# Expert 0's rows gathered transposed, in four pairs of column tiles between its first products, and ranks masked behind the transposes

## The chip, the core and the metric

The kernel runs on one core of a Trainium2 chip. The metric is the device time of one execution in microseconds, given as the median of several runs. Engines are named TensorE (PE in the rows, PEld for its weight loads), VectorE (DVE), ScalarE (ACT), GpSimd (POOL) and SyncE (SP), which issues most of the transfers.

## What is computed

The reference runs two model blocks over 512 rows of 1024 columns. The change lies in the first block's mixture of experts: 16 experts, each of which takes the 64 rows with the highest router score (its capacity).

```python
logits = einsum('bsd,de->bse', h, w_router)
aff = softmax(logits); scores = transpose(aff, (0, 2, 1))
gate, idx = top_k(scores, 64)
xin = h[bidx, idx]                       # 64 rows of 1024 for each of 16 experts
g = einsum('becd,edf->becf', xin, w_gate)
u = einsum('becd,edf->becf', xin, w_up)  # 1024 x 2048 each
eo = einsum('becf,efd->becd', silu(g) * u, w_down)
out = zeros.at[bidx, idx].add(gate[..., None] * eo)
```

`h` is the normalised row times `norm2_g`. All of it is in f32. Before it lie a recurrence, a Fourier mix and an output projection; behind it lies the second block.

## The kernel before

**Routing.** TensorE transposes the scores to `score` (16 experts x 512 rows, L807). VectorE runs eight rounds of `max` and `match_replace` (L1774, L1775), each of which sets the next eight scores to -1. Then it makes `taken` (1.0 where a score is below -0.5, L1781), a running sum of it into `rank` (L1782), and `rank` times `taken`, so that a chosen row has its place 1 to 64 and any other 0. TensorE transposes `rank` to 512 rows by 16 experts (L814), ScalarE copies that to `posT` (L1268), and `select(e)` compares one column of `posT` with the numbers 1 to 64, which makes `sel` (128 x 4 x 64), a one at (row, place). While VectorE is in its last rounds, TensorE runs three products that nobody reads (`busy(3)`, L638), started by `nearly`.

**Gather.** `gather` (L823) multiplies `sel` as stationary part with the rows `xres` (512 moving columns) over four row tiles, for the lower and the upper 512 columns into the two halves of bank 0: eight products of 64 output rows. ScalarE copies the bank to `xg`, `gathered_transposes` (L840) makes four 128x128 transposes of every second column of `xg`, and VectorE multiplies them by `norm2_g` into `xinT` (8 tiles of 128 x 64). For the experts 1 to 15 all this runs inside the expert before; for expert 0 it stands alone, ahead of its first product.

**An expert.** It has twelve units of weights, 2 MB each: eight for gate and up in turn (`m` = 0 to 7, unit `m` needs the tiles 2(m//2) and 2(m//2)+1 of `xinT`), four for down. A unit m < 8 is eight products with 64 x 512 results (L872), two column halves of the array at a time. The last product of a unit adds one to `unit_used`. Behind the eight units come the gather of the next expert, transposes of `act` (L888) and of `gsel` (L894), the four down units (L911), the transposes of `xg` and the scatter (L940).

**The stream of weights.** Nine buffers (six `wide`, three `early`) and one more, `extra`, hold units. SyncE issues the loads in order. The loads 0 to 9 of expert 0 go out ahead of the expert stage. Load 10 (a down unit) waits for one unit used, load 11 for two. From expert 1 on the wait reads

```python
n = (r + 1) * E_UNITS + m
sp.wait_ge(unit_used, i * (TURN * E_UNITS) + (B1_UNITS + n - MOE_RING + 1))
```

with `E_UNITS` 12, `B1_UNITS` 12 (units of the first part, all used by then) and `MOE_RING` 9; in the first turn `i` is 0, and `n` is 12 for expert 1's first unit.

**Banks.** PSUM has eight banks. `bank_full[b]` counts what TensorE has finished in a bank and `bank_read[b]` what has been read from it; `Jobs` counts both ahead of time (`uses`, `told`), and the expert's waits add these counts as `moe_uses` and `moe_told`.

Of the kernel before, what the change touches and what calls it, by code (L numbers as in the profile page):

```python
# [35 lines left out]
P = 128  # L36
# [98 lines left out]
def build(nc, x, cols_d, cst_d, wbd_d, w_in, dft_s, w_out, w_gate, w_up, w_down, gf_d, w_in2, relp,  # L135
          bc_d, w_glu, w_ao, w_so, w_out2, gfin_d, out, u_dram, y_dram, x_dram, l_dram):
    with ExitStack() as ctx:
# [81 lines left out]
        ones = area("ones", ends["rank"], S, parts=NE)  # L219
        logT = area("logT", ends["xinT"], P)  # L220
        assert ends["ones"] <= ends["eo"]
        gf_half = area("gf_half", ends["actT"], 512)
# [68 lines left out]
        def sem(name):  # L291
# [23 lines left out]
        soft_in, aff_ready, pos_ready = (  # L315
            sem("soft_in"), sem("aff_ready"), sem("pos_ready"))
        nearly, sel_ready, gsel_ready, tanh_ready, act_ready = (
            sem("nearly"), sem("sel_ready"), sem("gsel_ready"), sem("tanh_ready"), sem("act_ready"))
# [53 lines left out]

        jobs.uses[0] += 2
        jobs.told[0] += 2
        moe_uses, moe_told = list(jobs.uses), list(jobs.told)
# [237 lines left out]
        def _(pe):  # L613
# [195 lines left out]
            pe.wait_ge(nearly, 1)  # L809
            busy(3)  # L810
            pe.wait_ge(pos_ready, 1)
            b = start("posT")
# [31 lines left out]
            def expert(e, turn, r, final=False):  # L844
# [17 lines left out]

                bank_free(0, 0 if first else -1)
                for b in range(1, 5):
                    bank_free(b, 0)
                for m in range(KT):
                    w = arrived(m).rearrange("p (i n) -> p i n", i=2)
                    for i in range(2):
                        k = 2 * (m // 2) + i
                        for q in range(4):  # L870
                            o = 64 * (q % 2)
                            last = pe.matmul(bank[1 + 2 * (m % 2) + q // 2][o:o + 64, :], xinT[:, k, :],  # L872
                                             w[:, i, q * 512:(q + 1) * 512], start=(k == 0), stop=(k == KT - 1))
                    last.then_inc(unit_used, 1)
                    if final and m == 3:
                        for b in range(8):
                            if b not in range(1, 5):
                                bank_free(b, 0)
                        gather(added)
# [57 lines left out]
                for o, b in enumerate(SCATTER):  # L937
# [3 lines left out]
                              start=True, stop=True).then_inc(bank_full[b], 1)  # L941

            pe.wait_ge(sel_ready, 1)
            pe.wait_ge(bank_read[0], moe_uses[0] - 2)
            gather()
            pe.wait_ge(bank_read[0], moe_uses[0] - 1)
            gathered_transposes()
            expert(0, None, 0)
# [146 lines left out]
        def _(act_e):  # L1095
# [165 lines left out]
            for t in range(TT):  # L1261
# [4 lines left out]
            copy_out("scoreT", score, bank[jobs.bank("scoreT")][0:NE, :])  # L1266
            full(act_e, "posT")
            read("posT", act_e.activation(posT[:, :, 0:NE], bank[jobs.bank("posT")][:, 0:TT * NE].rearrange("p (t e) -> p t e", t=TT),  # L1268
                                          ACT.Copy))


            act_e.wait_ge(bank_full[0], moe_told[0] - 1)
            act_e.activation(xg, bank[0][:, :], ACT.Copy).then_inc(bank_read[0], 1)

# [291 lines left out]
        def _(dve):  # L1566
# [206 lines left out]
            for i in range(CAP // 8):  # L1773
# [5 lines left out]
                else:  # L1779
                    link(last)  # L1780
            link(dve.tensor_scalar(taken, score, -0.5, None, ALU.is_lt))  # L1781
            link(dve.tensor_tensor_scan(rank, ones, taken, 0.0, ALU.mult, ALU.add))  # L1782
            tt(rank, rank, taken, ALU.mult).then_inc(pos_ready, 1)
            was_read(dve, "posT")
# [20 lines left out]
            gated(0).then_inc(gsel_ready, 1)  # L1805
            dve.wait_ge(bank_full[0], moe_told[0])
            gathered()
            dve.wait_ge(gsel_ready, 1)
# [484 lines left out]
```

## Time and profile before

| what | value |
|---|---|
| median of 3 runs | 1505.63 us |
| lowest and highest | 1503.8, 1506.67 us |
| profiled execution, its own time | 1503.47 us |
| its span | 1501.5 us |
| TensorE busy | 1380.9 us, 92% |
| VectorE, ScalarE, GpSimd busy | 551.9, 323.5, 122.9 us |
| moved from and to memory | 466.86 MB, mean 311 GB/s |

The span is the time from the first to the last instruction that the profiler records; the execution's own time is 1.97 us longer. A busy TensorE is not one at its peak: products are pipelined, so that the rows of two of them overlap. How far apart they start tells more than how long each is. The expert stage takes from about 176 to about 1090 us. The granted clock of TensorE is a number from 0 to 1, where 1 is 2.4 GHz and 0.5 is 1.2 GHz.

### The profile page before, as it was taken

How to read it: one execution, taken by the hardware profiler on the slowest of the kernel's cores; microseconds unless marked ns; L12 is line 12 of the kernel's file. 1: busy time of each engine (PE TensorE's matmuls, PEld its weight loads, DVE VectorE, ACT ScalarE, POOL GpSimd, SP SyncE). 2: the span in 40 equal slices, each digit the busy share in tenths (PEclk: the TensorE clock that was granted, in tenths of full speed). 3: DMA queues.
4: the chain of work that ended last, by engine and by line, in shares of the span. 5: the costliest groups of instructions: out<-in, count | busy, mean ns of one | idle time of the engine just before them, and what ended most of it. 6: DMA issues, size and time to landing. Idle time of an engine off the chain costs nothing.

```text
span 1501.5 us, 16922 instructions
## 1 busy us (share of the span) xinstructions
PE 1380.9 (92%) x6781; PEld 752.0 (50%) x6781; DVE 551.9 (37%) x975; ACT 323.5 (22%) x516; POOL 122.9 (8%) x204
## 2 busy tenths in 40 slices
PE   7999599999998998988988989889899999999997
PEld 6778333443332332332333323323368877888875
DVE  6675502121120111101201201213268588856663
ACT  5883100010010010000000100102042344433322
POOL 2000000000000000000000000002022314450001
PEclk9999899999999999999999999999999999999999
DMA  9125799999999999999999999999956123344221
GB/s 343 23 93 243 287 411 425 428 428 428 427 429 428 428 429 429 428 429 429 428 430 428 429 429 427 429 427 428 399 192 156 57 77 89 99 154 144 92 105 56
DMA packets 68035, 466.86 MB, mean 311 GB/s; under 512 B 5648, under 2 KB 32528, under 8 KB 43280
## 3 DMA queue, kind: packets, MB, share of 16 engines
q1 hardware_dynamic: 63152, 454.71, 73.6%
q0 software_dynamic: 4544, 10.98, 3.0%
q8 instruction: 37, 0.61, 0.2%
q10 hardware_dynamic: 288, 0.45, 0.1%
q14 instruction: 14, 0.11, 0.0%
HBM read 458.03 MB, written 7.05 MB: 310 GB/s over the span
## 4 chain that ended last, share of the span: by engine, by line
PE 59%; DMA 32%; DVE 4%; ACT 3%; issue 2%; SPq 0%; POOL 0%; DVEq 0%; POOLq 0%; ACTq 0%
DMA wide<-in_w_up 21%; PE bank L911 12%; DMA early<-in_w_up 11%; PE bank L872 10%; PE bank L646 8%; PE bank L648 8%; PE bank L647 8%; PE bank L823 4%; PE bank L888 1%; DMA ring<-in_w_in 1%; PE bank L986 1%; PE bank L1012 1%; PE bank L940 1%; PE bank L672 1%; PE bank L677 0%
## 5 line engine op out<-in xcount | busy, mean ns | idle before, releaser
L872 PE MATMUL bank<-wide,xinT 128*64 128x512 f32 x1376 | 307.5, 596 | 46.1 <-DMA wide<-in_w_up 25.7
L872 PEld LDWEIGHTS bank<-wide,xinT 128*64 128x64 f32 x1376 | 96.3, 137 | 254.2 <-issue 169.3
L872 PE MATMUL bank<-early,xinT 128*64 128x512 f32 x672 | 151.1, 596 | 23.4 <-DMA early<-in_w_up 13.6
L1579 DVE SCALAR_TENSOR_TENSOR th<-th,bank 128x512 f32<-128x512 f32 x32 | 20.6, 684 | 409.9 <-ACT th L1297 409.9
L911 PE MATMUL bank<-wide,actT 128*64 128x512 f32 x672 | 149.4, 595 | 4.3 <-issue 3.0
L646 PE MATMUL bank<-hT_lo,ring_r 128*128 128x512 f32 x352 | 138.6, 394 | 1.4 <-ACT gt L1169 1.1
L647 PE MATMUL bank<-hT_hi,ring_r 128*128 128x512 f32 x352 | 137.1, 389 | 0.0
L648 PE MATMUL bank<-hT_hi,ring_r 128*128 128x512 f32 x352 | 137.0, 389 | 0.0
L1297 ACT ACTIVATE th<-bank 128x512 f32<-128x512 f32 x32 | 17.4, 594 | 492.2 <-PE bank L872 492.2
L872 PEld LDWEIGHTS bank<-early,xinT 128*64 128x64 f32 x672 | 46.8, 137 | 125.8 <-issue 80.6
L1576 DVE TENSOR_TENSOR ring_r<-ring,ring_r 128x2048 fp32r<-128x2048 f32 x38 | 87.1, 2292 | 57.9 <-ACT ring_r L1138 57.7
L911 PEld LDWEIGHTS bank<-wide,actT 128*64 128x64 f32 x672 | 53.9, 137 | 90.9 <-issue 77.9
L1576 DVE TENSOR_TENSOR xinT<-bank,cols 128x512 f32<-128x512 f32 x16 | 11.1, 691 | 211.1 <-PE bank L840 211.1
L1138 ACT ACTIVATE ring_r<-ring 128x2048 fp32r<-128x2048 f32 x38 | 72.7, 1913 | 51.9 <-PE bank L648 31.5
L911 PE MATMUL bank<-early,actT 128*64 128x512 f32 x336 | 75.5, 595 | 1.8 <-issue 1.5
L646 PEld LDWEIGHTS bank<-hT_lo,ring_r 128*128 128x128 f32 x352 | 66.1, 188 | 20.6 <-issue 5.4
L648 PEld LDWEIGHTS bank<-hT_hi,ring_r 128*128 128x128 f32 x352 | 66.1, 188 | 13.8
L647 PEld LDWEIGHTS bank<-hT_hi,ring_r 128*128 128x128 f32 x352 | 66.1, 188 | 13.2
L1576 DVE TENSOR_TENSOR nrm<-nrm,bank 128x512 f32<-128x512 f32 x112 | 68.2, 681 | 6.5 <-PE bank L940 6.5
L1469 POOL TENSOR_SCALAR stat<-stat 128x1 f32<-128x1 f32 x4 | 0.8, 189 | 814.1 <-ACT act L1286 813.9
L823 PE MATMUL bank<-xres,sel 128*64 128x512 f32 x256 | 57.7, 592 | 0.8 <-issue 0.8
L940 PE MATMUL bank<-eo,gselT 64*128 64x512 f32 x240 | 56.7, 600 | 1.0
(399 smaller groups left out, 1692.7 us busy)
## 6 DMA issues: line engine op xcount, KB each, us to landing
wide<-in_w_gate SPq DMA_DIRECT2D x43, 2048.0 KB, 39.9
wide<-in_w_up SPq DMA_DIRECT2D x43, 2048.0 KB, 37.8
wide<-in_w_down SPq DMA_DIRECT2D x42, 2048.0 KB, 38.5
early<-in_w_gate SPq DMA_DIRECT2D x21, 2048.0 KB, 40.1
early<-in_w_up SPq DMA_DIRECT2D x21, 2048.0 KB, 39.2
early<-in_w_down SPq DMA_DIRECT2D x21, 2048.0 KB, 38.6
ring<-in_w_in SPq DMA_DIRECT2D x26, 1024.0 KB, 5.5
ring<-in_w_out SPq DMA_DIRECT2D x8, 1024.0 KB, 4.9
```

The lines of the kernel that those rows point to most:

```text
L646: pe.matmul(dst, a[0], b[1], start=first, stop=False)
L647: pe.matmul(dst, a[1], b[0], start=False, stop=False)
L648: return pe.matmul(dst, a[0], b[0], start=False, stop=last)
L672: pe.matmul(bank[jobs.bank(name)][:, :], w_top[:, k, n * P:(n + 1) * P], hT_hi[:, k, :], start=(k == order[0]), stop=False)
L823: last = pe.matmul(bank[0][CAP * q:CAP * q + CAP, :], sel[:, t, :], rows[:, t, 512 * q:512 * q + 512], start=(t == 0), stop=(t == TT - 1))
L872: last = pe.matmul(bank[1 + 2 * (m % 2) + q // 2][o:o + 64, :], xinT[:, k, :], w[:, i, q * 512:(q + 1) * 512], start=(k == 0), stop=(k == ...
L911: last = pe.matmul(bank[7][64 * n:64 * n + 64, :], actT[:, j // 2 * 4 + i, at:at + 64], w[:, i, n * 512:n * 512 + 512], start=(j == 0 and ...
L940: pe.matmul(bank[b][:, :], gselT[64 * n:64 * n + 64, t, :], eo[64 * n:64 * n + 64, :], start=True, stop=True).then_inc(bank_full[b], 1)
L1138: act_e.activation(hi_of(unit), used(unit, ring[slot_of(unit)]), ACT.Copy).then_inc(w_hi, 1)
L1297: act_e.activation(th[:, b, :], bank[1 + b][:, :], ACT.Tanh, scale=0.5).then_inc(tanh_ready, 1)
L1576: return dve.tensor_tensor(out_, a, b, op)
L1579: return dve.scalar_tensor_tensor(out_, a, s, b, op0, op1)
```

## The change

Three edits, all around expert 0.

- The product of `rank` and `taken` on VectorE (16x512) goes. `taken` is transposed too (four transposes into bank 4, behind `busy(3)`), ScalarE copies it to the new `takenT` (128x64), and VectorE multiplies the transposed ranks in their bank with it straight into `posT`.
- Expert 0's `gather`, the copy to `xg`, its transposes and its one product into `xinT` go. In their place stands `turned_pair(j)`, four times, which has `xres` as stationary part (every second column of 256, so 128 of them) and `sel` as moving part of 64 columns, and gives two turned tiles at once: 2 x 4 products. VectorE multiplies each pair by `norm2_g` into its two tiles of `xinT`.
- Pair 0 stands ahead of expert 0's first unit, and the pairs 1, 2 and 3 behind its units 0, 1 and 2. Each pair has a bank of its own (0, 5, 6, 7). The other experts are as before.

```diff
-        jobs.uses[0] += 2
-        jobs.told[0] += 2
+        jobs.add("takenT", 4)
+        PAIR_BANKS = (0, 5, 6, 7)
+        for b in PAIR_BANKS:
+            jobs.uses[b] += 1
+            jobs.told[b] += 1
...
             busy(3)
+            pe.wait_ge(taken_ready, 1)
+            b = start("takenT")
+            for t in range(TT):
+                last = pe.transpose(b[:, t * NE:(t + 1) * NE], taken[:, t * P:(t + 1) * P], ident[0:NE, 0:NE])
+            finish("takenT", last)
             pe.wait_ge(pos_ready, 1)
...
-                bank_free(0, 0 if first else -1)
+                if not first:
+                    bank_free(0, -1)
                 for b in range(1, 5):
                     bank_free(b, 0)
                 for m in range(KT):
+                    if first and m % 2 == 0:
+                        bank_free(PAIR_BANKS[m // 2], 0)
...
                     last.then_inc(unit_used, 1)
+                    if first and m < 3:
+                        turned_pair(m + 1)
...
+            def turned_pair(j):
+
+                b = PAIR_BANKS[j]
+                pe.wait_ge(bank_read[b], moe_uses[b] - 1)
+                for i in range(2):
+                    for t in range(TT):
+                        last = pe.matmul(bank[b][:, i * CAP:(i + 1) * CAP], xres[:, t, 2 * P * j + i:2 * P * (j + 1):2],
+                                         sel[:, t, :], start=(t == 0), stop=(t == TT - 1))
+                last.then_inc(bank_full[b], 1)
+
             pe.wait_ge(sel_ready, 1)
-            pe.wait_ge(bank_read[0], moe_uses[0] - 2)
-            gather()
-            pe.wait_ge(bank_read[0], moe_uses[0] - 1)
-            gathered_transposes()
+            turned_pair(0)
             expert(0, None, 0)
...
-            full(act_e, "posT")
-            read("posT", act_e.activation(posT[:, :, 0:NE], bank[jobs.bank("posT")][:, 0:TT * NE].rearrange("p (t e) -> p t e", t=TT),
-                                          ACT.Copy))
-
-
-            act_e.wait_ge(bank_full[0], moe_told[0] - 1)
-            act_e.activation(xg, bank[0][:, :], ACT.Copy).then_inc(bank_read[0], 1)
+            copy_out("takenT", takenT, bank[jobs.bank("takenT")][:, 0:TT * NE])
...
-            link(dve.tensor_scalar(taken, score, -0.5, None, ALU.is_lt))
-            link(dve.tensor_tensor_scan(rank, ones, taken, 0.0, ALU.mult, ALU.add))
-            tt(rank, rank, taken, ALU.mult).then_inc(pos_ready, 1)
+            dve.tensor_scalar(taken, score, -0.5, None, ALU.is_lt).then_inc(taken_ready, 1)
+            dve.wait_ge(taken_ready, 1)
+            dve.tensor_tensor_scan(rank, ones, taken, 0.0, ALU.mult, ALU.add).then_inc(pos_ready, 1)
+            was_read(dve, "takenT")
+            full(dve, "posT")
+            read("posT", tt(posT[:, :, 0:NE], bank[jobs.bank("posT")][:, 0:TT * NE].rearrange("p (t e) -> p t e", t=TT),
+                            takenT.rearrange("p (t e) -> p t e", t=TT), ALU.mult))
             was_read(dve, "posT")
...
-            dve.wait_ge(bank_full[0], moe_told[0])
-            gathered()
+            for j, b in enumerate(PAIR_BANKS):
+                dve.wait_ge(bank_full[b], moe_told[b])
+                tt(xinT[:, 2 * j:2 * j + 2, :], bank[b][:, 0:2 * CAP].rearrange("p (i c) -> p i c", i=2),
+                   col("g2w", 2 * j, 2).unsqueeze(2).to_broadcast([P, 2, CAP]), ALU.mult).then_inc(bank_read[b], 1)
             dve.wait_ge(gsel_ready, 1)
             select(1).then_inc(sel_ready, 1)
```

TensorE from the warm-up products to the first units, as it was. A row is a line, the result, the operands (moving part first) and a shape; `wide_73` to `wide_76` and `wide_77` are the first units' buffers.

```order
L638 MATMUL bank<-xres,cst 128x512 x3
L814 MATMUL bank<-cst,rank 128x16 x4
L823 MATMUL bank<-xres,sel 64x512 x8
L840 MATMUL bank<-cst,xg 128x128 x4
L872 MATMUL bank<-wide_73,xinT 64x512 x8
L872 MATMUL bank<-wide_74,xinT 64x512 x8
L872 MATMUL bank<-wide_76,xinT 64x512 x8
L872 MATMUL bank<-wide_75,xinT 64x512 x8
L872 MATMUL bank<-wide_77,xinT 64x512 x8
```

The same place as it is now.

```order
L643 MATMUL bank<-xres,cst 128x512 x3
L819 MATMUL bank<-cst,taken 128x16 x4
L824 MATMUL bank<-cst,rank 128x16 x4
L964 MATMUL bank<-sel,xres 128x64 x8
L885 MATMUL bank<-wide_73,xinT 64x512 x8
L964 MATMUL bank<-sel,xres 128x64 x8
L885 MATMUL bank<-wide_74,xinT 64x512 x8
L964 MATMUL bank<-sel,xres 128x64 x8
L885 MATMUL bank<-wide_76,xinT 64x512 x8
L964 MATMUL bank<-sel,xres 128x64 x8
L885 MATMUL bank<-wide_75,xinT 64x512 x8
L885 MATMUL bank<-wide_77,xinT 64x512 x8
```

One set of eight products stands ahead of the first unit where eight products and four transposes stood, and three further sets now stand between the first and the fourth unit.

VectorE behind the last round of the top scores, as it was.

```order
L1781 TENSOR_SCALAR taken<-score 16x512
L1782 SCALAR_TENSOR_TENSOR rank<-ones,taken 16x512
L1576 TENSOR_TENSOR rank<-rank,taken 16x512
L1576 TENSOR_TENSOR sel<-posT,cst 128x256
L1576 TENSOR_TENSOR gsel<-sel,aff 128x512
L1576 TENSOR_TENSOR xinT<-bank,cols 128x4x2x64
L1576 TENSOR_TENSOR sel<-posT,cst 128x256
```

The same place as it is now.

```order
L1798 TENSOR_SCALAR taken<-score 16x512
L1800 SCALAR_TENSOR_TENSOR rank<-ones,taken 16x512
L1593 TENSOR_TENSOR posT<-bank,takenT 128x4x16
L1593 TENSOR_TENSOR sel<-posT,cst 128x256
L1593 TENSOR_TENSOR gsel<-sel,aff 128x512
L1593 TENSOR_TENSOR xinT<-bank,cols 128x128 x4
L1593 TENSOR_TENSOR sel<-posT,cst 128x256
```

The product of 16x512 is replaced by one of 128x64 that reads a bank, the one product into `xinT` by four of a quarter of its size, and the second `select` stands behind all four.

## Rows read from the trace of the kernel before

**Rows 1.** The page: the chain that ended last, shares of the span by line.

```profile
DMA wide<-in_w_up 21%; PE bank L911 12%; DMA early<-in_w_up 11%; PE bank L872 10%; PE bank L646 8%; PE bank L648 8%; PE bank L647 8%; PE bank L823 4%; PE bank L888 1%; DMA ring<-in_w_in 1%; PE bank L986 1%; PE bank L1012 1%; PE bank L940 1%; PE bank L672 1%; PE bank L677 0%
```

**Rows 2.** The chain in order of time: start us, us, what.

```profile
182.55 27.69 PE bank L872 x128
...
380.70 37.44 DMA wide<-in_w_up
```

**Rows 3.** SyncE's DMA issues in order of time: start us, us, queue, line, transfer.

```profile
186.25 3.76 SPq L561 DMA_DIRECT2D wide<-in_w_down  x2
196.72 0.35 SPq L561 DMA_DIRECT2D wide<-in_w_gate  x1
```

**Rows 4.** Stretches: length, busy PE, PEld, DVE, ACT, POOL, clock, DMA share, GB/s.

```profile
179.00:187.00 8.00, 6.53 (x34) 2.35 (x31) 1.02 (x2) 0.60 (x1) 0.00 (x0) 1.00 0.01 2
187.00:196.70 9.70, 9.70 (x48) 3.20 (x46) 0.00 (x0) 0.00 (x0) 0.00 (x0) 1.00 1.00 399
196.70:199.00 2.30, 2.30 (x14) 0.81 (x12) 0.00 (x0) 0.00 (x0) 0.00 (x0) 1.00 0.86 285
199.00:300.00 101.00, 99.99 (x474) 38.91 (x472) 18.98 (x30) 7.71 (x14) 0.62 (x1) 1.00 1.01 426
300.00:1060.00 760.00, 688.30 (x3168) 255.25 (x3164) 132.56 (x209) 59.24 (x108) 10.57 (x22) 1.00 1.01 427
```

**Rows 5.** Instructions in order of time, ranks to first expert product; releaser in brackets.

```profile
170.04 4.83 PE L638 MATMUL bank<-xres,cst 128*128 128x512 f32 x6 [9.63 <-DVE score L1775]
...
173.46 1.21 DVE L1782 TENSOR_TENSOR_SCAN rank<-ones,taken 16x512 f32<-16x512 f32 x1
...
174.70 0.68 DVE L1576 TENSOR_TENSOR rank<-rank,taken 16x512 f32<-16x512 f32 x1
...
175.44 0.42 PE L814 MATMUL bank<-cst,rank 16*128 16x16 f32 x4 [0.57 <-DVE rank L1576]
175.89 0.23 ACT L1268 ACTIVATE posT<-bank 128x64 f32<-128x64 f32 x1 [14.86 <-PE bank L814]
176.15 0.43 DVE L1576 TENSOR_TENSOR sel<-posT,cst 128x256 f32<-128x256 f32 x1 [0.77 <-ACT posT L1268]
...
176.68 3.65 PE L823 MATMUL bank<-xres,sel 128*64 128x512 f32 x16 [0.82 <-issue]
...
180.37 0.60 ACT L1273 ACTIVATE xg<-bank 128x512 f32<-128x512 f32 x1 [4.25 <-PE bank L823]
...
181.02 0.74 PE L840 MATMUL bank<-cst,xg 128*128 128x128 f32 x4 [0.69 <-ACT xg L1273]
181.81 0.69 DVE L1576 TENSOR_TENSOR xinT<-bank,cols 128x512 f32<-128x512 f32 x1 [4.50 <-PE bank L840]
...
182.55 3.65 PE L872 MATMUL bank<-wide,xinT 128*64 128x512 f32 x16 [0.78 <-DVE xinT L1576]
```

**Rows 6.** Passes with 128x128 loads, TensorE, by time; then by line: ns min/median/max.

```profile
213.60 0.51 PE L888 MATMUL bank<-cst,act 128*128 128x128 f32 x2
...
213.60 1.23 PE L888 MATMUL bank<-cst,act 128*128 128x128 f32 x8
...
214.66 0.60 PE L894 MATMUL bank<-cst,gsel 128*128 128x128 f32 x4
...
1274.65 0.56 PE L1059 MATMUL bank<-ubuf,toep 128*128 128x64 f32 x4
1275.04 0.44 PE L1061 MATMUL bank<-hbd,wc 128*128 128x128 f32 x2
...
L888 PEld LDWEIGHTS bank<-cst,act x128: 195/209/223, 213.6 to 1072.6; 128*128 128x128 f32 x128
...
L1059 PEld LDWEIGHTS bank<-ubuf,toep x64: 191/192/193, 1238.0 to 1345.8; 128*128 128x128 f32 x64
L1059 PE MATMUL bank<-ubuf,toep x64: 222/275/276, 1238.1 to 1345.9; 128*128 128x64 f32 x64
```

**Rows 7.** DVE's product for `aff`, 128x64, in order of time.

```profile
159.53 0.23 DVE L1576 TENSOR_TENSOR aff<-aff,stat 128x64 f32<-128x64 f32 x1
```

More of the change, by code:

```diff
@@ L220, in build @@
         logT = area("logT", ends["xinT"], P)
+        takenT = area("takenT", ends["gselT"] + P, TT * NE)
         assert ends["ones"] <= ends["eo"]
@@ L316, in build @@
             sem("soft_in"), sem("aff_ready"), sem("pos_ready"))
+        taken_ready = sem("taken_ready")
         nearly, sel_ready, gsel_ready, tanh_ready, act_ready = (
```

## The prediction, made before the changed kernel ran

> **What bounds the kernel now.** Read the chain of waits first. The page's line for it gives the transfers of `w_up` 32% of the span, all of them in the expert stage [rows 1], and the chain told in order of time says from when: from 182.55 us on it is expert 0's products, without a wait, and from 380.70 us on it is a DMA that sets the next step, 37.44 us in one piece [rows 2]. So the first three experts are bound by TensorE and the others by the stream of weights. What counts then is whether the stream has holes. The stretches [rows 4] show it full (share 1.01, 426 and 427 GB/s) from 199 to 1060 us, and not before: 0.01 from 179 to 187, 1.00 at 399 GB/s from 187 to 196.7, and 0.86 at 285 GB/s from 196.7 to 199. A stream that is full from there to the end of the stage ends later or earlier only by what moves its start. The question is so not what the gather costs TensorE but which event lets the stream go.
>
> SyncE's queue answers [rows 3]. The load numbered 10 (a `w_down` quarter) is issued at 186.25 us, number 11 behind it, and number 12, the first of expert 1, at 196.72 us. By the code, number 12 waits for `unit_used` of 12 + 12 - 9 + 1 = 16, which is four units of expert 0 used; number 10 waits for one. Loads 10 and 11 together are 4.2 MB (a load is 2 MB); 399 GB/s over 9.7 us are 3.9 of them by 196.7, so they end shortly before 198. The hole at 285 GB/s stands right where they end, and load 12 has been issued for 1 to 2 us only. So **the end of the stage hangs on the moment when expert 0's fourth unit is used, r3 = 196.72 us**, and the moment of the first, r0 = 186.25 us, has only as much to say as the hole is wide (0.86 against 1.01 over 2.3 us, about 0.35 us by share, 0.8 us by rate).
>
> **The change part by part.** I call the time between the select for expert 0 (DVE ends it at 176.15 + 0.43 = 176.58 us) and the first expert product (182.55) the gather's path: 5.97 us [rows 5]. It is 16 passes of the gather from 176.68, the copy of `xg` (0.60), four transposes (0.74), and `xinT` (0.69).
>
> (A) Ranks and flags. Before, the path is scan (to 174.67), product with the flags (174.70, 0.68), four transposes (175.44, 0.42), ACT's copy (175.89, 0.23), select (176.15). The product of 16x512 goes, a product of 128x64 comes behind the transposes in place of the copy. The small product costs about 0.23 us, as the 128x64 product of `aff` does [rows 7], so it equals the copy that it replaces. 0.68 + 0.03 us would be gained, but the transposes of the flags are written behind the three warm-up products, and those end at 170.04 + 4.83 = 174.87 us, 0.2 us after the scan. Eight transposes in place of four then stand on the path; four are 0.42 us long with the last one's 0.21 us in it, so each takes 0.07 and the four more 0.28 us. Their copy on ACT (0.23) lies beside the second four. Posted: flags 174.87 to 175.15, ranks to 175.57, product to 175.85, select ends 176.31. That is 0.27 us earlier. Bounds: 0.68 earlier at best, 0.2 later if the copy should end last.
>
> (B) The first pair. The new call makes 2 x 4 products with a 128x128 stationary part (`xres`, every second column) and 64 moving columns. In this trace every f32 product is two passes (eight products of a unit are 16 rows), so it is 16 passes, each with its own load of 128 columns. No row shows a strided load with two passes; the nearest are these. Two-pass products with 128x128 loads and 64 columns, contiguous: from L1059's first at 1274.65 to L1061's at 1275.04 four passes go, 0.098 us each. Strided transposes: L888's first two span 0.51 us and all eight 1.23; less the last one's 0.283 us, the second starts 0.23 behind the first and six more follow in 0.72, 0.12 us each. Contiguous transposes: (0.60 - 0.273) / 3 = 0.109 us [rows 6]. The stride costs about a tenth. I take L888's rhythm, since stride and load size are those of the new call: T = 0.23 + 15 x 0.12 = 2.03 us for a pair when others follow. The ends are 16 x 0.098 = 1.56 us, and from L840's four ((0.74 - 0.283) / 3 = 0.152 us, [rows 5]) 16 x 0.152 = 2.44 us.
>
> The Trainium skill (TensorE: Matmul & The Clock Gate, "LDWEIGHTS (loading the stationary operand)") has a weight load take its column count over 1.2 in ns, which is 107 ns for 128 columns, with no term for a stride. By it T would be 1.71 us and the sum below about 1.3 us in place of 2.5; the trace's contiguous 0.109 us agrees, its strided 0.12 us does not.
>
> The new path is: 0.10 us from select to TensorE as before, 1.91 to the last pass's start, 0.28 for that pass (L1059 shows 275 ns), 0.04, DVE's product of 128x128, 0.05. DVE takes 0.69 us for 512 columns from a bank and 0.23 for 64; between them 128 come to 0.30. Sum 2.68 us in place of 5.97: **3.29 us saved**. With (A), r0 comes at 186.25 - 3.56 = 182.69 us.
>
> (C) The other three pairs. They stand behind the units 0, 1 and 2, so all three lie between r0 and r3, on an engine that has no pause there (27.69 us for 128 passes, no wait [rows 2]). Nothing hides them: **3 x 2.03 = 6.09 us**. DVE's three products lie beside the units' 3.43 us each and cost nothing; the select for expert 1 moves behind them to some 195 us, and its reader is the gather behind unit 7, at 210 us. ScalarE loses a copy that nobody else waited for. The bank waits of the new calls are met long before.
>
> (D) The sum at r3: -0.27 - 3.29 + 6.09 = **+2.53 us**, r3 = 199.25 us. Loads 10 and 11 start 3.6 us and 1.5 us earlier, are through by about 195, and the 16 DMA queues then stand idle for some 5 us until load 12. The earlier start is given back, and the fourth slot comes later than now. From load 12 on both streams run as before, with TensorE's first three experts and the full stream later by the same 2.53 us, and so the end. The profiled execution took 1503.47 us (1501.5 span and 1.97 around it), so 1506.0 by its own time; the median of the runs is 1505.63, 2.16 above it, and 1505.63 + 2.53 = **1508.2 us** is the forecast. With T at its ends the sum is +0.7 (T 1.56) and +4.1 us (T 2.44), 1506.3 to 1509.8. It is zero at T = 1.39 us, 0.087 us for a pass.
>
> A measurement of this kernel can tell about 0.2% from no change, here 3.0 us; that is reached from T = 2.15 us on.
>
> **The rivals.**
> 1. The stream goes by its first load. If the order of the loads mattered less than the idle time of the queues, the stage would end earlier by what r0 moves, 3.56 us: 1502.1 us, faster by 0.24%. For it: the queues carry nothing from 179 us to 187 [rows 4], and the change shortens that. Against it: load 12's issue at 196.72 [rows 3] and the hole behind it. It would decide if T were so short that loads 10 and 11 still ran at r3.
> 2. The load of the stationary part does not hide behind the running pass. Then a pass costs its load's own length, 209 ns for strided 128x128 (L888's loads, median; 192 for L1059's) [rows 6]: T = 3.34 us, the first path 3.91 in place of 5.97, the others 10.03, sum -0.27 - 2.06 + 10.03 = +7.7, **1513.3 us**, slower by 0.5%. It decides from a pass of 0.136 us on. For it: the stride lengthens these loads from about 140 to 209 ns in transposes, and with two passes on top it could lengthen them more. Against it: L1059's loads are 192 ns long and its passes follow at 98.
> The Trainium skill (same page, "The mechanism") says that a weight load overlaps a running product only where the row groups differ, and here all use the same rows. By that rule the trace would show L1059 passes at least 192 ns apart; it shows 98, so I hold it unlikely here.
> 3. Passes are paced by their moving columns alone. A 512-column pass takes 0.43 us (128 in 27.69, two at a time), 64 columns 0.054 us: T = 0.86 us, path 1.58, sum -0.27 - 4.39 + 2.59 = -2.1, 1503.6 us. L1059 speaks against it.
> 4. Nothing moves, because the hole before load 12 or some later hole takes it up: 1505.6 us. The rows show none after 199 us.
>
> **How the numbers follow.** Forecast 0.72, of which 0.52 within 0.2% and 0.20 above it (T over 2.15 us, or (A) at its late end); rival 1 0.09, faster; rival 2 0.10, slower; rival 3 0.06 and rival 4 0.03, both within. So faster 0.09, same 0.61, slower 0.30. The range takes rival 3 and reaches above the high end of T and by the spread of the runs (1.8 us below their median, 1.0 above) beyond it: 1503.6 to 1511.5, which leaves out rivals 1 and 2.
>
> **What would show it.** In the changed kernel's trace: select ends near 176.3 us; TensorE's first expert product near 179.0; load 10 issued near 182.7 and load 12 near 199.2, with a stretch of some 5 us between them in which the DMA share is near zero; the starts of a pair's passes 0.12 us apart; the first DMA piece of the chain in expert 3 some 2.5 us later than 380.70. I am wrong if load 12 is issued before 196.7, if the stage's end moves by another amount than load 12 does, or if a hole in the stream opens or closes after 205 us.

## The result, and the profile after

The changed kernel takes 1510.02 us (median of 7 runs, 1509.11 to 1510.48) against 1505.63 us for the kernel before (7 runs, 1503.80 to 1506.83): ratio 1.0027, 95% interval 1.0017 to 1.0037, slower by 4.4 us. The forecast was 1508.2 us, +2.5. The profiled execution of the changed kernel took 1509.8 us, span 1508.0, so the two profiled executions lie 6.3 us apart (spans 6.5): that of before, at 1503.47 us, was faster than all seven of its timed runs. I follow the two traces here.

First the path from the ranks to expert 0's first product, in order of time (start us, us, engine, line), the counterpart of [rows 5]:

```profile
170.39 4.76 PE L643 MATMUL bank<-xres,cst 128*128 128x512 f32 x6 [9.63 <-DVE score L1792]
...
173.80 1.21 DVE L1800 TENSOR_TENSOR_SCAN rank<-ones,taken 16x512 f32<-16x512 f32 x1
...
175.08 0.42 PE L819 MATMUL bank<-cst,taken 16*128 16x16 f32 x4
...
175.85 0.23 DVE L1593 TENSOR_TENSOR posT<-bank,takenT 128x64 f32<-128x64 f32 x1 [0.84 <-ACT takenT L1144]
176.25 0.43 DVE L1593 TENSOR_TENSOR sel<-posT,cst 128x256 f32<-128x256 f32 x1 [0.18 <-DVE posT L1593]
...
176.78 2.90 PE L964 MATMUL bank<-sel,xres 128*128 128x64 f32 x16 [1.04 <-issue]
179.72 0.29 DVE L1593 TENSOR_TENSOR xinT<-bank,cols 128x128 f32<-128x128 f32 x1 [2.31 <-PE bank L964]
...
180.27 5.75 PE L885 MATMUL bank<-wide,xinT 128*64 128x512 f32 x16 [0.58 <-DVE xinT L1593]
```

The scan starts 0.34 us later than before; everything from here on is read from the scan's start. The select ends at 176.68 us, 2.88 us behind it, where before took 3.12 [rows 5]: the forecast said 0.27 us less, it is 0.24. The flags' transposes start at 175.08 us, when the scan has ended at 175.01. The small product costs the 0.23 us that were taken from [rows 7]. Then the first pair takes 2.90 us where 2.2 were worked out, and the first unit 5.75 us where the unit before took 3.65.

The stretches say why. The columns are those of [rows 4]; the third number from the right is the granted clock:

```profile
174.50:177.50 3.00, 1.96 (x16) 1.32 (x15) 1.86 (x4) 0.22 (x1) 0.00 (x0) 1.00 1.02 437
177.50:184.50 7.00, 6.42 (x22) 3.37 (x23) 0.29 (x1) 0.00 (x0) 0.00 (x0) 0.51 0.03 11
...
187.00:195.00 8.00, 8.00 (x49) 4.48 (x50) 0.58 (x2) 0.00 (x0) 0.00 (x0) 1.00 1.00 358
195.00:200.00 5.00, 5.00 (x32) 2.80 (x30) 0.62 (x2) 0.00 (x0) 0.00 (x0) 1.00 0.62 265
200.00:203.00 3.00, 3.00 (x16) 1.01 (x14) 0.00 (x0) 0.00 (x0) 0.00 (x0) 1.00 0.00 0
203.00:300.00 97.00, 95.89 (x454) 37.78 (x452) 18.98 (x30) 7.71 (x14) 0.62 (x1) 1.00 1.00 420
300.00:1060.00 760.00, 689.57 (x3174) 256.24 (x3172) 128.57 (x204) 59.27 (x108) 10.59 (x22) 1.00 1.01 428
```

From 177.5 to 184.5 us TensorE has 0.51 of its clock, which is the 1.2 GHz level; in [rows 4] it stands at 1.00 in every row. It had risen at 174.3 us during the unread products and fell inside the first pair, 0.9 us behind its start. This was not one odd execution: the mean granted clock of a whole run is 0.990 in six of the seven runs of the changed kernel, and as low as that in seven of the 77 runs of the kernel before that stand beside the experiments. The same rows show the hole that was forecast: 265 GB/s from 195 to 200, nothing from 200 to 203, and a full stream from there to 1060 us.

SyncE's issues, counterpart of [rows 3]:

```profile
186.05 5.95 SPq L566 DMA_DIRECT2D wide<-in_w_down  x2
203.07 0.35 SPq L566 DMA_DIRECT2D wide<-in_w_gate  x1
```

Load 10 goes at 186.05 us (forecast 182.7) and load 12 at 203.07 (forecast 199.2), 6.35 us later than before. The chain in order of time, counterpart of [rows 2]:

```profile
180.27 5.75 PE bank L885 x16
186.02 2.03 PE bank L964 x16
188.04 3.58 PE bank L885 x16
...
387.20 36.75 DMA wide<-in_w_up
```

A pair behind a unit takes 2.03 us from its start to the next unit's, to the digit what was worked out for it. The first DMA piece of the chain starts at 387.20 us in place of 380.70. That start is only the moment when TensorE comes to wait; its end is what the stream sets, and it moves from 418.14 to 423.95 us, 5.8 us. The last two expert loads are issued at these times, before and then after:

```profile
1041.30 3.77 SPq L561 DMA_DIRECT2D wide<-in_w_down  x2
```

```profile
1047.55 3.77 SPq L566 DMA_DIRECT2D wide<-in_w_down  x2
```

They move by 6.25 us where load 12 moved by 6.35 and the span by 6.5. The delay of load 12 comes out at the end nearly whole.

### The profile page after: what moved, and what is told of

Read it like the earlier page. It is cut to its first block, busy times and chain, and to the rows that moved or that the text cites. A ratio compares the mean times of both kernels' runs of the same rounds, so it can differ in the third digit from the quotient of the medians.

```text
span 1508.0 us, 17000 instructions
## 1 busy us (share of the span) xinstructions
PE 1388.4 (92%) x6829; PEld 759.7 (50%) x6829; DVE 552.2 (37%) x978; ACT 323.3 (21%) x515; POOL 122.8 (8%) x204
## 4 chain that ended last, share of the span: by engine, by line
PE 60%; DMA 32%; DVE 4%; ACT 3%; issue 2%; POOL 0%; DVEq 0%; POOLq 0%; ACTq 0%
DMA wide<-in_w_up 21%; PE bank L926 12%; DMA early<-in_w_up 11%; PE bank L885 10%; PE bank L651 8%; PE bank L653 8%; PE bank L652 8%; PE bank L833 3%; PE bank L903 1%; PE bank L1008 1%; PE bank L1034 1%; PE bank L964 1%; PE bank L955 1%; PE bank L677 1%; PE bank L687 0%
## 5 line engine op out<-in xcount | busy, mean ns | idle before, releaser
L1593 DVE TENSOR_TENSOR xinT<-bank,cols 128x512 f32<-128x512 f32 (+1 forms) x19 | 11.5, 608 | 227.8 <-PE bank L850 206.8
L833 PE MATMUL bank<-xres,sel 128*64 128x512 f32 x240 | 54.0, 592 | 0.0
```

Source lines behind the costliest of these rows:

```text
L833: last = pe.matmul(bank[0][CAP * q:CAP * q + CAP, :], sel[:, t, :], rows[:, t, 512 * q:512 * q + 512], start=(t == 0), stop=(t == TT - 1))
L1593: return dve.tensor_tensor(out_, a, b, op)
```

## The experiments

Each kernel was timed beside the kernel before on the same chip, except the one where that is said. The medians of before were 1504.89 us (e1 to e4, 29 runs), 1505.32 (e5 to e8, 27 runs) and 1505.31 (e9 and e10, 21 runs). Scan start to select end and select end to first unit are read from each trace. A trace is one execution, and the runs of one kernel lie up to 5 us apart.

### e1, the mask edit alone

The first edit on the kernel before; its `gather`, `xg` and transposes stay.

```diff
+        jobs.add("takenT", 4)
...
-            tt(rank, rank, taken, ALU.mult).then_inc(pos_ready, 1)
...
+            read("posT", tt(posT[:, :, 0:NE], bank[jobs.bank("posT")][:, 0:TT * NE].rearrange("p (t e) -> p t e", t=TT),
+                            takenT.rearrange("p (t e) -> p t e", t=TT), ALU.mult))
```

> Only the first edit (flags transposed and multiplied behind the ranks), the gather as before. Theory: this part gives what was posted, select ends 0.25 us earlier, the dense gather follows and the granted clock stays at 1.00 from 174.5 us on, load 12 is issued 0.25 us earlier than before: 1505.4 us. Rival (the extra transposes and the shorter pause are what lets the clock fall at 177.7 us): a stretch at 0.50 of some 7 us shows here too and the time is some 3 us over the kernel before.

Measured: 1506.34 us, ratio 1.0009 (1.0000 to 1.0018), 1.5 us over its kernel before where 0.25 us less was expected. The order of time around the warm-up:

```profile
170.18 5.45 PE L641 MATMUL bank<-xres,cst 128*128 128x512 f32 x6 [9.63 <-DVE score L1781]
...
173.59 1.21 DVE L1789 TENSOR_TENSOR_SCAN rank<-ones,taken 16x512 f32<-16x512 f32 x1
...
175.57 0.41 PE L817 MATMUL bank<-cst,taken 16*128 16x16 f32 x4
...
176.74 0.42 DVE L1582 TENSOR_TENSOR sel<-posT,cst 128x256 f32<-128x256 f32 x1 [0.18 <-DVE posT L1582]
```

and one stretch behind it:

```profile
178.00:185.00 7.00, 5.53 (x28) 2.14 (x26) 1.02 (x2) 0.60 (x1) 0.00 (x0) 1.00 0.01 5
```

The clock holds at 1.00, so the mask edit is not what lets it fall. But the edit gains nothing in this trace: the unread products last until 175.63 us here, 0.83 us behind the scan's end (0.14 in the changed kernel's trace), the flags' transposes wait for them, and the select ends 3.57 us behind the scan's start, later than the 3.12 of before. Load 12 goes at 197.31 us, 0.46 us later than before, counted from the scan's start, and the last two expert loads 0.62. The forecast's 0.25 us held in one execution and not in this one. This trace is the fastest of the eleven runs; what makes the median 1.5 us slower it can't show. The two slowest runs, 1508.0 and 1508.3 us, are the two with the lowest mean clock, 0.990.

### e2, the pairs alone

The second edit on the kernel before; the ranks are masked and copied as before.

> Only the second edit (four turned pairs), the ranks as before. Theory: the clock falls to 0.50 for some 7 us during or right behind the first pair, because of its thin passes where the gather's 512-column passes stood; first pair 2.9 us, first unit 5.75 us; load 12 issued 6.3 us later than before, 1510.3 us. Rival (the clock fell because of the mask edit, or by chance in one execution): clock 1.00 throughout, first unit 3.4 us, load 12 only 2.8 us later, 1508.4 us.

Measured: 1510.17 us, ratio 1.0029 (1.0017 to 1.0040). Stretches and chain:

```profile
177.00:179.80 2.80, 2.07 (x16) 1.96 (x16) 1.17 (x3) 0.00 (x0) 0.00 (x0) 1.00 0.11 47
179.80:183.40 3.60, 3.46 (x10) 1.21 (x12) 0.00 (x0) 0.00 (x0) 0.00 (x0) 0.53 0.00 0
```

```profile
177.29 2.08 PE bank L958 x16
...
179.94 5.25 PE bank L879 x16
...
187.22 3.58 PE bank L879 x16
```

The clock falls with the pairs alone, here behind the first pair in place of inside it, and for about 3.4 us (0.53 as a mean over 3.6) in place of the 7 that were expected. The first pair takes 2.08 us and the first unit 5.25. So the loss is that of the pairs, though the fall is not always equally long, and the time agrees with the changed kernel's. All seven runs have a mean clock of 0.989 or 0.990.

### e3, load 12 released by the third unit

The loads 12 to 18 refill buffers that are free one unit earlier than the loop's formula says, since load 9 went to `extra`. The first turn of SyncE's loop is written out, with that unit less.

```diff
-            with sp.Fori(0, NE // TURN) as i:
+            for r in range(TURN):
+                for m in range(E_UNITS):
+                    n = (r + 1) * E_UNITS + m
+                    early_slot = n - MOE_RING - 1 < MOE_RING
+                    sp.wait_ge(unit_used, B1_UNITS + n - MOE_RING + (0 if early_slot else 1))
+                    load_expert(r + 1, m, moe_ring[place(n) % MOE_RING], moe_full[place(n) % MOE_RING])
+            with sp.Fori(1, NE // TURN) as i:
```

> The changed kernel, but the loads 12 to 18 wait for one unit less, which is what their buffers need, so load 12 follows the third unit and not the fourth. Theory (the stage's end hangs on when load 12 may go): load 12 issued near 197.4 instead of 203.1 us, a small hole before load 13, 4.8 to 5.7 us less than the changed kernel: 1504.3 to 1505.2 us. Rival (TensorE's own time in the first three experts, or the stream's first load, sets the end): within 1 us of the changed kernel, 1510 us.

Measured: 1505.43 us (11 runs), ratio to before 1.0002 (0.9993 to 1.0011), 4.6 us less than the changed kernel by the medians, 3.9 by the distance of each to its own kernel before; 4.8 to 5.7 were expected. SyncE's issues, then the first DMA piece of the chain:

```profile
185.85 5.95 SPq L566 DMA_DIRECT2D wide<-in_w_down  x2
197.09 0.33 SPq L566 DMA_DIRECT2D wide<-in_w_gate  x1
202.70 0.33 SPq L566 DMA_DIRECT2D wide<-in_w_up  x1
```

```profile
386.99 32.55 DMA wide<-in_w_up
```

Nothing on TensorE was taken away; the clock falls here too, from 177.1 to 183.9 us, and TensorE comes to its first wait for the stream at 386.99 us, as late as in the changed kernel. What moved are the releases of the loads 12 to 18, that of load 12 by 5.98 us, and load 13 now follows the fourth unit. The piece ends 4.4 us earlier than in the changed kernel, and the span is 4.4 us shorter. This shows that the end hangs on when the stream may go, and not on when TensorE gets through the first three experts.

It does not take the change's loss away, though. The kernel before gains from the same release too (e7). With it in both, the changed kernel lies 0.5 us over its kernel before and the kernel before 1.6 us under, so the change still costs 2.1 us. The traces say the same: the last two expert loads go at 1043.10 us here and at 1041.06 in e7, with scans that start within 0.04 us of each other. The loads still follow TensorE's units, which the pairs delay: load 13 goes at 202.70 us here and at 197.03 in e7.

### e4, the pause ahead of the first pair filled

```diff
             finish("posT", last)
+            busy(1)
             pe.wait_ge(normed, 2 * TT)
```

> The changed kernel with one more unread 512-column product in the pause of 1.04 us between the transposed ranks and the first pair. Theory A (the pause before the pair makes the clock fall): clock stays 1.00, first pair 2.0 and first unit 3.6 us, 3.1 us less, 1507 us. Theory B (the thin passes of the pair make it fall whatever stands before them): it falls to 0.50 as in the changed kernel, 1510 us.

Measured: 1507.77 us, ratio 1.0015 (1.0006 to 1.0024), 2.9 us over its kernel before, and 2.25 us less than the changed kernel by the medians (1.5 by the distances to before). The clock did as theory A had it; 3.1 us less were expected. Chain, then a stretch:

```profile
175.96 1.06 PE bank L643 x2
177.01 2.06 PE bank L965 x16
...
179.65 3.65 PE bank L886 x16
```

```profile
178.00:185.00 7.00, 6.42 (x41) 3.96 (x40) 0.29 (x1) 0.00 (x0) 0.00 (x0) 1.00 0.16 35
```

One unread product in a pause of about 1 us, and the clock stays at 1.00. The pair has the same thin passes. Together with e1, where the same pause is followed by the gather's passes of 512 columns and the clock also holds, this says that neither the pause nor the thin passes alone make it fall: it falls where both stand together, in all four traces that have both (the changed kernel, e2, e3, e8), and in none of the other eight. Whether the product helps because it fills the pause or because it is dense work is not told apart here. The mean clock is 0.992 in nine of the eleven runs.

This is the changed kernel without the clock's fall, and the forecast's sum can be held against it. Load 12 goes at 200.36 us, 26.66 behind the scan's start; before it is 196.72 - 173.46 = 23.26. That is +3.40 us against +2.53 forecast. The select ends 3.19 us behind the scan's start, 0.07 later than before in place of 0.27 earlier (0.34). From there to the first unit it is 2.76 us in place of 2.68 (0.08). The four units without their pairs take 14.62 us to load 12's issue where before takes 14.17 (0.45): a unit behind a pair takes 3.58 us and not 3.43. The last two expert loads go at 1044.91 us, 3.37 us later than before, counted from the scan's start, so here too the end moves as load 12 does.

### e5, all pairs ahead of the first unit

On e4's kernel.

```diff
-                    if first and m < 3:
-                        turned_pair(m + 1)
...
-            turned_pair(0)
+            for j in range(4):
+                turned_pair(j)
```

> The kernel of e4 (clock held by one more unread product), with all four pairs ahead of the first unit. Theory (load 12, which follows the fourth unit, sets the end): the first unit's release comes 6.1 us later than in e4, near 189.4 us, but the fourth's at the same time, near 200.2 us, so the time is that of e4 within 0.6 us: 1507.8 us. Rival (the stream's first load counts, load 10 behind the first unit): 6 us more, 1513.8 us.

Measured: 1506.65 us, ratio 1.0005 (0.9996 to 1.0014), 1.3 us over its own kernel before where e4 lies 2.9 over its. SyncE's issues:

```profile
189.36 3.76 SPq L566 DMA_DIRECT2D wide<-in_w_down  x2
199.84 0.35 SPq L566 DMA_DIRECT2D wide<-in_w_gate  x1
```

The first release comes 6.0 us later than in e4 (183.33) and the fourth 0.5 us earlier, and the time did not rise by 6: it lies about 1 us lower, a little outside the 0.6 that was expected. The stream's first load does not count, as long as the loads 10 and 11 are through when load 12 goes.

The interleaving costs something here. From the select's end to load 12 it takes 21.92 us against 23.47 in e4, 1.55 us less, with the clock at 1.00 in both: a pair in the row takes 1.89 us and not 2.03, the units 3.43 and not 3.58, and TensorE's wait for the first pair's `xinT` (0.58 us in e4) is hidden by the pairs behind it. Part of that does not reach the end, since in this execution the unread products end later and the select with them, by 0.67 us. With the pause filled as in e4, 64 passes of 64 columns stand in one row for 7.72 us, and the clock stays at 1.00.

### e6, pairs later and load 12 earlier

On e4's kernel: the pairs 1, 2 and 3 behind the units 0, 2 and 4, just ahead of need, and e3's release.

```diff
-                    if first and m < 3:
-                        turned_pair(m + 1)
+                    if first and m in (0, 2, 4):
+                        turned_pair(m // 2 + 1)
```

> The kernel of e4, with the pairs 1, 2 and 3 behind the units 0, 2 and 4 in place of 0, 1 and 2, and the loads 12 to 18 waiting for one unit less (as in e3). Theory: load 12 issued near 192.5 us while load 11 still runs, load 13 near 198.1, no hole in the stream from 190.5 us on; the stream ends some 6 us earlier than in e4 and 2.9 earlier than in the kernel before: 1501.3 to 1502.0 us. Rival (TensorE's added passes, three pairs of 2.0 us, must be paid somewhere in the first three experts): no earlier than the kernel before, 1504.9 us or more.

Measured: 1503.74 us, ratio 0.9989 (0.9980 to 0.9998), 1.6 us less than the kernel before, where the changed kernel lies 4.4 over its own. SyncE's issues, then the stretches:

```profile
183.46 5.95 SPq L566 DMA_DIRECT2D wide<-in_w_down  x2
192.51 0.33 SPq L566 DMA_DIRECT2D wide<-in_w_gate  x1
198.12 0.33 SPq L566 DMA_DIRECT2D wide<-in_w_up  x1
```

```profile
192.00:240.00 48.00, 47.25 (x238) 20.48 (x236) 10.15 (x18) 3.85 (x7) 0.62 (x1) 1.00 1.00 420
240.00:245.00 5.00, 5.00 (x26) 1.66 (x24) 0.50 (x1) 0.00 (x0) 0.00 (x0) 1.00 0.85 305
245.00:300.00 55.00, 54.64 (x260) 21.52 (x258) 9.25 (x15) 3.86 (x7) 0.00 (x0) 1.00 1.00 428
```

The issues came as expected, and the stream is nearly full to 240 us. Of the 2.9 us expected, nearly half is then lost in a new place: 305 GB/s from 240 to 245 us, 1.4 us by the rate of 428. Expert 1's first unit starts only at 238.11 us (234.25 before). Load 21, the second of expert 1's own down loads, waits for that unit and is issued at 241.80 us, 8.5 us behind load 20, and the two after it wait for the next units: the stream has caught up with TensorE. The rival was right to that extent: once the stream may go earlier, TensorE's three added pairs are paid in expert 1.

### e7, the kernel before with e3's release alone

> The kernel before, with only the loads 12 to 18 waiting for one unit less. Theory: load 12 issued near 193.3 in place of 196.7 us, the hole behind 196.7 (0.8 us by its rate) closes, 0.8 us less than the kernel before: 1504.1 us. If the hole was not a cost: no change.

Measured: 1503.72 us, ratio 0.9992 (0.9983 to 1.0001), 1.6 us less by the medians where 0.8 were expected; the interval just holds no change. Counted from the scan's start, this trace has the last two expert loads 0.72 us earlier than before, close to the 0.8. A stretch:

```profile
196.70:199.00 2.30, 2.30 (x14) 0.75 (x12) 0.00 (x0) 0.00 (x0) 0.00 (x0) 1.00 1.02 435
```

The hole of [rows 4] (285 GB/s from 196.7 to 199) is gone. With one constant changed, this is as fast as e6 (1503.74 us on the same chip), so the whole change, with the clock held and the pairs placed better, adds nothing to it.

### e8, the pairs' columns taken side by side

```diff
-                        last = pe.matmul(bank[b][:, i * CAP:(i + 1) * CAP], xres[:, t, 2 * P * j + i:2 * P * (j + 1):2],
+                        last = pe.matmul(bank[b][:, i * CAP:(i + 1) * CAP], xres[:, t, 2 * P * j + i * P:2 * P * j + (i + 1) * P],
```

> The changed kernel with the pairs' stationary part taken from 128 neighbouring columns in place of every second one; the first expert then gets its columns in another order than its weights have them, so its output differs. It measures the stride's cost by itself. By the rows of before a contiguous load is paced 0.098 to 0.109 us and a strided one 0.12: the undisturbed pairs 1 to 3 take 1.6 to 1.75 us each in place of 2.03. If the stride costs nothing, 2.03 us.

One execution, 1511.33 us. The chain:

```profile
186.95 1.93 PE bank L964 x16
188.88 3.58 PE bank L885 x16
```

A pair takes 1.93 us in place of 2.03, 1.93 / 16 = 0.121 us a pass in place of 0.127, the step from unit to pair and back included in both. So the stride costs 0.1 us a pair, and not the 0.3 to 0.45 that I expected: nearly all of the pace is there with neighbouring columns too. The clock fell in this execution as well; its first unit took 6.55 us, and pairs 1 to 3 ran when it had risen again.

### e9, the mask edit with an earlier warm-up

On e1's kernel: the unread products begin one round of the top scores earlier, four in place of three.

```diff
-                if i == CAP // 8 - 3:
+                if i == CAP // 8 - 4:
...
-            busy(3)
+            busy(4)
```

> The kernel of e1 (mask edit alone), with the unread products begun one round of the top scores earlier and four of them in place of three, so that they end before the scan does. Theory (the mask edit gives only what the end of the warm-up lets through): the flags' transposes start by 174.7 us, right behind or before the scan's end, and from the scan's start to the select's end it takes 2.4 to 2.7 us, where before takes 3.12 and e1 3.57; 0.5 us less than the kernel before. Rival (the wait is not the warm-up's): as e1, 3.5 us.

Measured: 1503.84 us, ratio 0.9993 (0.9984 to 1.0002). The order of time:

```profile
168.82 6.63 PE L641 MATMUL bank<-xres,cst 128*128 128x512 f32 x8 [8.13 <-DVE score L1781]
...
173.72 1.21 DVE L1789 TENSOR_TENSOR_SCAN rank<-ones,taken 16x512 f32<-16x512 f32 x1
...
175.38 0.42 PE L817 MATMUL bank<-cst,taken 16*128 16x16 f32 x4
...
176.55 0.43 DVE L1582 TENSOR_TENSOR sel<-posT,cst 128x256 f32<-128x256 f32 x1 [0.18 <-DVE posT L1582]
```

The median lies 1.5 us under its kernel before, where e1 lies 1.5 over and 0.5 less was expected; its interval just holds no change. This trace doesn't show the reason that I gave. Here the clock rose only at about 174.7 us, 5.9 us behind the first unread product, the products ended at 175.45, and scan start to select end took 3.26 us. In e10 the same products ended at 174.07. What the earlier start does over many executions the one trace can't say. The mean clocks hint at it: 0.992 or 0.993 in nine of its eleven runs, in ten of 21 of the kernel before. That it is the cause is not shown.

### e10, e6 with the earlier warm-up

> The kernel of e6 with the same earlier warm-up as e9. Theory: all of expert 0 starts 0.6 us earlier than in e6, the clock stays 1.00, both the load releases and the later hole near 241 us move with it: 1503.1 us, where e6 measured 1503.7. If the longer distance between warm-up and first pair lets the clock fall again: 1506 us.

Measured: 1503.02 us, ratio 0.9982 (0.9973 to 0.9991), the lowest median of all, 2.3 us under the kernel before; 1503.1 us was expected. The order of time:

```profile
168.53 5.54 PE L649 MATMUL bank<-xres,cst 128*128 128x512 f32 x8 [8.13 <-DVE score L1799]
...
173.43 1.21 DVE L1807 TENSOR_TENSOR_SCAN rank<-ones,taken 16x512 f32<-16x512 f32 x1
...
175.62 0.43 DVE L1600 TENSOR_TENSOR sel<-posT,cst 128x256 f32<-128x256 f32 x1 [0.18 <-DVE posT L1600]
```

Here the unread products end ahead of the scan, and the select ends 2.62 us behind the scan's start, 0.5 less than before. The clock stays at 1.00.

## Why the prediction was right, and where it was not

**What sets the end: right, and shown.** The fourth unit's release of load 12. It moved 6.35 us between the two traces, the last expert loads 6.25 and the span 6.5. In e3 the releases were moved back, load 12's by 5.98 us, with TensorE as late as before, and the span went back by 4.4; why the other 1.6 did not was not followed further; load 13 then waits for the fourth unit. In e5 the first release moved 6 us and the time did not follow, which speaks against rival 1.

**(C) The three interleaved pairs: right.** 2.03 us each, forecast 2.03, strided 128-column loads at L888's pace. What was missed is that a unit next to a pair takes 3.58 us and not 3.43, 0.45 us in all. The pace itself, 0.12 us a pass, is that of e5's row (7.72 us for 64). The rivals on the pace are out: 0.054 us a pass would have been 0.86 us a pair, and loads that don't hide 3.34. The prediction took the loads' stride for part of the pace; e8 has it at 0.006 us a pass. The Trainium skill (TensorE: Matmul & The Clock Gate, "The mechanism") says that a weight load overlaps a running product only where the row groups differ. These traces do not agree: the loads all use the same rows and are recorded with 196 ns each (e5, median), and the passes follow at 0.12 us.

**(A) The masks: a mean taken from one execution.** +0.27 us was right to 0.03 in the changed kernel's own profile. But it hung on the unread products' end at 174.87 us, read off one execution. How long three of them take depends on when the clock rises inside them: 4.83 us in [rows 5], 4.76 in the changed kernel, 5.45 in e1, 5.49 in e5, 4.42 in e3. The select then ends from 2.62 (e3) to 3.86 us (e5) behind the scan's start, with 3.12 before. Over the seven traces with this edit and three unread products ahead of it the mean is 3.29 us; over the three without the edit (before, e2, e7) it is 3.19. So on this showing the term is worth nothing. e10, whose unread products end ahead of the scan, is where the edit does what was meant: 2.62 us.

**(B) The first pair: the step that failed.** "The new path is ... Sum 2.68 us" was worked out from passes at the full clock, and the unit behind it was taken as before. The clock had no term in the sum and no rival, though in the trace of before it rises only inside the unread products just ahead of this place; its 1.00 in every row of [rows 4] was carried over to another mix of passes. The path was 3.59 us, and the first unit 5.75. By steps against the forecast of +2.53, the trace of after has +6.01 us from scan start to load 12, 3.48 more: 0.03 in the ranks, 0.91 from select to first unit, 2.54 in the units. Of that, e4 without the fall has 0.08 and 0.45, so the clock cost 0.83 + 2.09 = 2.9 us in this execution; the medians of e4 and the changed kernel give 1.5 to 2.3.

**Sign and size.** "Within 0.2%" was called likeliest with 0.61, and slower with 0.30; it is slower by 0.27%, with an interval of 0.17 to 0.37%. The way was right and the size was not: 4.4 us by the medians for 2.5. Of the 6.0 us in the trace of the changed kernel the mechanism of the forecast gave 2.5, its own small terms 0.6 (0.9 in e4), and the clock 2.9. The range held the time because it reached above T's high end (1509.8) by the spread of the runs, not because the clock had been thought of. That much of it was luck.

**Where the expected gain went.** The change does take 3 us off the path to the first product where the clock holds (e4: 183.33 us against 186.25 for load 10). It is given back before load 12, since load 12 does not ask for the first unit but for the fourth. With the release one unit earlier in both kernels, 2.1 us of loss are left (e3 against e7), and with the clock held and the pairs later too, none (e6 against e7).

## What to carry to other kernels

Where a stage is bound by a stream of transfers, find the one wait that restarts the stream, cost every edit at that wait, and ask whether it is as early as its buffer allows: here one constant (e7) gave 1.6 us by the medians, with an interval that just holds no gain, and 0.7 in the trace. Work moved from ahead of the first step to between the steps was not hidden, since the wait stood behind them, and each step between two kinds of passes cost a little besides (e5).

Try what mends a change on the kernel before as well. What it gives there too (e7) is no part of the change's loss.

Where a kernel warms TensorE up with unread products, give the clock a term of its own in the sum as soon as the passes behind them change.

## What the runs showed of the hardware that was not expected

- The granted clock fell from the 2.4 to the 1.2 GHz level behind a pause of 0.8 to 1.0 us when passes of 64 columns came next, in four of four traces. It stayed when passes of 512 columns came next (before, e1, e7, e9), and when the pause was filled by one product (e4, e5, e6, e10). Behind the filled pause, 64 passes of 64 columns in a row did not make it fall (e5). Once fallen, it stayed low for 3.4 (e2) to about 7 us (the changed kernel, e8), during a unit of dense passes.
- The rise came 3.2 us (e3) to 6.0 us (e5) behind the first unread product, in kernels that run the same three products there, so that the same three took from 4.42 (e3) to 5.49 us (e5). Each is one trace of one kernel.
- The stride of two f32 columns in a 128-column weight load costs 0.006 us a pass (e8, one execution). The recorded length of these loads hardly moves either, 196 against 192 ns, where two lines of transposes, L888 with the stride and L894 without, have 209 and 140 ns. So the difference between those two lines was no measure of what the stride costs in the pairs.
